# Constants, bias rows and gate weights moved to the middle of the program, first weights in halves, a shorter warm-up

## The chip, the cores and the metric

One Trainium2 chip, eight cores, one launch. Each core computes the output of its own 64 of the 512 positions and repeats the work on keys and values that all positions share. The cores exchange nothing. The metric is the device time of the slowest core, in microseconds (us).

## The reference

One decoder layer on x (512 positions, 1024 columns), all in fp32, cut to what the change touches:

```python
shift, scl, gate = jnp.split(c @ w_ada + b_ada, 3, axis=-1)
h = x * (1 + scl[:, None]) + shift[:, None]
qa, ka, va, za, qb, kvb, gb, zb = jnp.split(h @ w_in, IN_OFFSETS, axis=-1)
...
bias = bias_tbl[:, :, t5_bucket(dist * dist_scale)]      # rel_bias, 32 buckets x 16 heads
logits = jnp.where(mask, logits + bias[:, :, None], NEG)  # dilated and sparse attention
...
gt = sigmoid(gb);  o_b = gt[0] * o_cmp + gt[1] * o_slc + gt[2] * o_win
y = jnp.concatenate([o_a * silu(za), o_b * silu(zb)], axis=-1) @ w_out
return layer_norm(ALPHA * x + (1 + gate[:, None]) * y, ln_g, ln_b)
```

## The kernel before

All large inputs come as one stream of 78 pieces of 128 x 1024 fp32 (512 KB; an `x` piece is 256 KB), in the order of the table `STREAM`, each loaded by one DMA of SP's queue (`load(n)`, L374 to L378). The first nine have a place of their own, the others go round 15 slots: piece n waits until piece n-15 is used. Stage one needs, for each block k of 128 input columns, four pieces: `ash` and `asc` (rows of w_ada for shift and scale), `p1` (the first 1024 columns of w_in: keys and values of the sparse mixer, half of the dilated mixer's keys) and `x`.

For block k, VectorE reduces `ash` and `asc` against c (L623) to the shift and scale of 128 columns. ScalarE (L531) makes the modulated input from `x` twice: rounded (`h_hi`) and whole (`h_full`). GpSimd (L448) forms the rest `h_lo`. ScalarE (L475) and VectorE (L613) split the weights the same way into `w_hi` and a low part. TensorE then adds three products, hi x hi, lo x hi and hi x lo, each of four matmuls of 256 columns (L872) and six of 512 (L876), into all eight PSUM banks. I call these three products of one k a group; there are eight groups, k = 0 to 7.

After the groups TensorE makes the remaining dilated keys in two pieces `ka` (`project_keys`, L838 to L840, a threesome of matmuls for each k), and in the middle of the second one the queries (`project_q`, L922, 32 records) and their transposition (`turn_q`, L936), then the gate products (L953), then 13 units of scores (L988), value projections, transpositions `turn` (L1010), compression (L1065), z (L922) and so on to the output (L1169).

The bias: `consts` (34 rows of 592 values: one-hot buckets and the bias table, 78.6 KB) is loaded by ScalarE's queue at the start. TensorE multiplies the two (L862, L863), VectorE copies the 16 x 576 result (L640), SP writes it to memory (L391, `row_out`), and in the middle of the program ScalarE's queue reads it back skewed into `tb` (L363). ScalarE (L480) and GpSimd (L453) each shift a part of `tb`; the first scores are added to it by VectorE (L706).

Before stage one TensorE runs warm-up matmuls on ones (L850) in three lots: 3, then c spread to all partitions (L857), then 9, then the bias products, then 28. The fifth value bank of group 0 waits for the copy of the bias rows.

Of the kernel before, what the change touches and what calls it, by code (L numbers as in the profile page):

```python
# [60 lines left out]
WARM = 3, 9, 28  # L61
# [49 lines left out]
def build(nc, stream, xo_in, xres_in, cols_in, crow, bgate, gbw_in, w2_in, ln_g, ln_b, consts, rows, out):  # L111
    with ExitStack() as ctx:
# [73 lines left out]
        c_row = pt[0:1, 5 * SEQ:5 * SEQ + D]  # L186
        hid_rows = h_full[:, 0:2 * CMP_HID]
        onehot, rel = pt[0:N_B + 2, 0:TROW], pt[0:N_B + 2, TROW:TROW + 16]
# [39 lines left out]

        small_in, c_in, own_in, gbw_sem, late_in = (sem(n) for n in ("small_in", "c_in", "own_in", "gbw_in", "late_in"))
# [72 lines left out]
        def part_free(eng, n):  # L302

            if n == PT_SLOT:
                eng.wait_ge(row_out, 16)
            elif RING.index(n) >= NHI:
                piece_used(eng, RING[RING.index(n) - NHI])
# [160 lines left out]
        def _(act):  # L468
            act.dma_start(cols[:, :], cols_in).then_inc(small_in, 16)
            act.dma_start(pt[0:N_B + 2, 0:TROW + 16], consts).then_inc(small_in, 16)  # L470
# [65 lines left out]
            for k in range(KT):  # L536
                split_hi(k)
                src = landed(act, ("x", k))[:, 0:SEQ]
                act.wait_ge(ada_set, 2 * k + 2)
                scaled(hhv[:, k, :], src, k).then_inc(hh_set, 1)  # L540
                if k >= 2:
# [3 lines left out]
            values_b(0)  # L545
            values_b(1)
# [4 lines left out]
            split_hi(KA[1])  # L551
            keys_hi(4, 4, ka_done, 1)
            bias_rows(act, 0)
# [45 lines left out]
        def _(dve):  # L599
# [29 lines left out]
            dve.wait_ge(small_in, 32)  # L629
# [204 lines left out]
        def _(pe):  # L834
# [26 lines left out]
            pe.wait_ge(small_in, 32)  # L861
            mm(ps[0:16, 0:512], rel, onehot[:, 0:512], start=True, stop=True)  # L862
            mm(ps[0:16, 512:TROW], rel, onehot[:, 512:TROW], start=True, stop=True).then_inc(row_mm, 1)  # L863
            warm_up(WARM[2])

# [12 lines left out]
            for k in range(KT - 1):  # L878

                pe.wait_ge(hh_set, k + 1)  # L880
                pe.wait_ge(hi_set, k + 1)
                for which_w, which_h in ((0, 0), (1, 0), (0, 1)):
# [4 lines left out]
                    for b in P1_BANKS:  # L887
                        first = k == 0 and not which_w and not which_h
                        if first and b == 1:

                            pe.wait_ge(row_set, 1)
# [13 lines left out]
            def project_keys(m):  # L905
# [13 lines left out]
            def own_rows(b, k, piece):  # L919
# [4 lines left out]
                return ins  # L924

# [13 lines left out]
            def turn_q():  # L939

                pe.wait_ge(consts_set, 3)
                pe.wait_ge(bt_set, 1)
# [175 lines left out]
            for i in range(NU):  # L1118
# [6 lines left out]
                elif i < 8:  # L1125
                    compress1(i - 1)
                    turn(i - 2)
# [9 lines left out]
                elif i == 10:  # L1137
                    project_z(2)
# [3 lines left out]
                    values_br(1)  # L1142
                    project_z(3)
                else:
                    project_z(2 * i - 18)
                    turn(i - 2)
                    project_z(2 * i - 17)
            values_a(0)
            turn(NU - 2)
# [153 lines left out]
```

## Time and profile before

| | us |
|---|---|
| median of 3 runs | 163.36 (163.26 to 163.76) |
| the profiled execution | 163.84 |
| its span on the slowest core (core 3) | 162.0 |
| spans of the eight cores | 157.8 to 162.0 |

The profiled execution's time is 1.84 us more than its longest span; that is what lies around the program. The profile shows each engine's instructions with start and duration; PE is TensorE's matmuls, PEld its weight loads, DVE VectorE, ACT ScalarE, POOL GpSimd, SPq and ACTq the DMA issues of SP and ScalarE. An fp32 matmul on ones leaves two records.

### The profile page before, as it was taken

What the parts mean: (1) busy time and instruction counts of PE and PEld (TensorE: products, weight loads), DVE (VectorE), ACT (ScalarE), POOL (GpSimd) and SP (SyncE); (2) the same over time, 40 slices, a digit from 0 to 9 for tenths busy, and PEclk for the clock granted to TensorE, in tenths of its full rate; (3) what the DMA queues carried; (4) which work ended last, traced back from release to release, by engine and by line L of the source; (5) the groups of instructions that cost most, each with busy time, mean ns of one, the idle gap of its engine ahead of it and who ended that gap; (6) DMA issues with size and microseconds to landing.
All of it is one profiled execution on the core that took longest, in us unless ns stands there. A gap on an engine that the chain in (4) does not pass through costs nothing.

```text
span 162.0 us, 2435 instructions; the slowest of 8 cores (157.8 to 162.0 us)
## 1 busy us (share of the span) xinstructions
PE 154.3 (95%) x940; PEld 111.1 (69%) x940; DVE 87.4 (54%) x155; ACT 57.7 (36%) x91; POOL 25.9 (16%) x31
## 2 busy tenths in 40 slices
PE   6999999999999999999999999999999999999940
PEld 4568998888888888885367768586674635476720
DVE  0059367569666452596002436399863963563084
ACT  3224161453364162612036615034275344044100
POOL 6003030311332130000041410915000000000000
PEclk9999999999999999999999999999999999999996
DMA  5899999996899999999921999999999999600001
GB/s 126 254 253 290 296 328 326 307 329 266 282 286 290 304 337 355 354 323 321 301 81 66 348 306 314 314 333 338 339 377 368 286 358 306 179 0 4 0 2 65
DMA packets 13219, 41.76 MB, mean 258 GB/s; under 512 B 1636, under 2 KB 2148, under 8 KB 13208
## 3 DMA queue, kind: packets, MB, share of 16 engines
q1 hardware_dynamic: 12452, 40.39, 77.3%
q10 hardware_dynamic: 756, 1.22, 2.6%
q8 instruction: 7, 0.11, 0.3%
q14 instruction: 4, 0.03, 0.1%
HBM read 41.31 MB, written 0.30 MB: 257 GB/s over the span
## 4 chain that ended last, share of the span: by engine, by line
PE 94%; DVE 3%; POOL 0%; issue 0%; DVEq 0%; POOLq 0%
PE ps L876 21%; PE ps L850 9%; PE ps L922 9%; PE ps L838 7%; PE ps L872 7%; PE ps L840 7%; PE ps L839 7%; PE ps L1065 5%; PE ps L1010 4%; PE ps L1169 3%; PE ps L1027 2%; PE ps L857 2%; PE ps L988 2%; PE ps L1041 1%; PE ps L971 1%; PE ps L862 1%
## 5 line engine op out<-in xcount | busy, mean ns | idle before, releaser
L448 POOL TENSOR_TENSOR h_lo<-h_full,h_hi 128x512 fp32r<-128x512 f32 x8 | 10.7, 1338 | 45.3 <-ACT h_full L531 45.3
L850 PEld LDWEIGHTS ps<-ones 128*128 128x128 f32 x80 | 14.4, 282 | 3.1 <-issue 1.7
L850 PE MATMUL ps<-ones 128*128 128x128 f32 x80 | 15.2, 374 | 1.4 <-POOL ones L419 1.4
L489 ACT ACTIVATE lg<-lg,small 128x512 f32<-128x512 f32 x12 | 8.7, 723 | 20.1 <-DVE small L706 20.0
L613 DVE TENSOR_TENSOR raw_lo<-raw,w_hi 128x1024 fp32r<-128x1024 f32 x8 | 10.7, 1340 | 8.8 <-ACT w_hi L475 8.8
L922 PE MATMUL ps<-raw,ho 128*64 128x512 f32 x64 | 15.2, 602 | 0.0
L706 DVE CUSTOM_DVE_ANT_0 lg<-ps,tb 128x512 f32<-128x512 f32 x12 | 8.2, 690 | 11.2 <-PE ps L988 6.3
L838 PE MATMUL ps<-w_hi,h_hi 128*128 128x512 f32 x32 | 13.2, 414 | 0.0
L876 PE MATMUL ps<-h_lo,w_hi 128*128 128x512 f32 x48 | 13.2, 393 | 0.0
L840 PE MATMUL ps<-w_hi,h_lo 128*128 128x512 f32 x32 | 12.5, 392 | 0.0
L839 PE MATMUL ps<-raw_lo,h_hi 128*128 128x512 f32 x32 | 12.5, 390 | 0.0
L876 PE MATMUL ps<-h_hi,w_hi 128*128 128x512 f32 x48 | 12.4, 393 | 0.0
L475 ACT ACTIVATE w_hi<-raw 128x1024 fp32r<-128x1024 f32 x11 | 11.7, 1060 | 1.9 <-DMA raw<-in_stream 1.8
L531 ACT ACTIVATE h_hi<-raw,small 128x512 fp32r<-128x512 f32 x6 | 4.9, 820 | 20.1 <-DVE small L623 20.1
L753 DVE SCALAR_TENSOR_TENSOR c_bc<-raw,cols,c_bc 128x1024 f32<-128x1024 f32 x7 | 11.1, 1589 | 0.2
L442 POOL TENSOR_TENSOR raw_lo<-raw,w_hi 128x1024 fp32r<-128x1024 f32 x3 | 7.9, 2647 | 13.9 <-ACT w_hi L475 13.9
L876 PE MATMUL ps<-h_hi,raw_lo 128*128 128x512 f32 x36 | 10.1, 393 | 0.0
L876 PEld LDWEIGHTS ps<-h_lo,w_hi 128*128 128x128 f32 x48 | 8.6, 189 | 1.4
L876 PEld LDWEIGHTS ps<-h_hi,w_hi 128*128 128x128 f32 x48 | 8.5, 189 | 1.4
L623 DVE CUSTOM_DVE_ANT_0 raw<-raw,c_bc,small 128x1024 f32<-128x1024 f32 x6 | 7.7, 1279 | 3.1 <-DMA raw<-in_stream 3.1
L1010 PEld LDWEIGHTS ps<-ident,lg 128*128 128x128 f32 x48 | 5.3, 140 | 5.2 <-issue 4.8
L922 PEld LDWEIGHTS ps<-raw,ho 128*64 128x64 f32 x64 | 4.1, 136 | 6.9 <-issue 6.6
(176 smaller groups left out, 261.3 us busy)
## 6 DMA issues: line engine op xcount, KB each, us to landing
raw<-in_stream SPq DMA_DIRECT2D x63, 512.0 KB, 10.8
before_kt<-in_stream SPq DMA_DIRECT2D x4, 512.0 KB, 8.2
tb<-in_stream SPq DMA_DIRECT2D x3, 512.0 KB, 14.0
raw<-in_stream SPq DMA_DIRECT2D x6, 256.0 KB, 16.1
tb<-bias_rows ACTq DMA_DIRECT2D x4, 272.0 KB, 9.7
before_kt<-in_stream SPq DMA_DIRECT2D x1, 256.0 KB, 9.7
tb<-in_stream SPq DMA_DIRECT2D x1, 256.0 KB, 13.6
lg<-in_xo SPq DMA_DIRECT2D x1, 256.0 KB, 7.6
```

Of the source, the lines that this page charges most:

```text
L448: nc.gpsimd.tensor_tensor(hlv[:, k, :], h_full[:, SEQ * (k % 2):SEQ * (k % 2) + SEQ], hhv[:, k, :].bitcast(F32), ALU.subtract).then_inc(hl ...
L475: nc.scalar.activation(part(0, n), src, ACT.Copy).then_inc(hi_set, 1)
L613: nc.vector.tensor_tensor(part(1, n), src, part(0, n).bitcast(F32), ALU.subtract).then_inc(lo_dve, 1)
L753: nc.vector.scalar_tensor_tensor(out=gacc[:, :], in0=src, scalar=c_col[:, m:m + 1], in1=gacc[:, :], op0=ALU.mult, op1=ALU.add).then_inc(ga ...
L838: mm(dst, ah, bh, start=start, stop=False, skip_group_check=True)
L839: mm(dst, ah, bl, start=False, stop=False, skip_group_check=True)
L840: return mm(dst, al, bh, start=False, stop=stop, skip_group_check=True)
L850: mm(bank(WARM_BANK, 0, P), ones[:, :], ones[:, :], start=True, stop=True)
L872: ins = mm(bank(b, 256 * t, 256), h[:, k, o:o + P], w[:, 512:768], start=start and t == 0, stop=stop, skip_group_check=True)
L876: return mm(bank(b), w[:, o:o + P], h[:, k, :], start=start, stop=stop, skip_group_check=True)
L922: ins = mm(bank(b)[OWN * half:OWN * half + OWN, :], HO[:, k, :], piece[:, 512 * half:512 * half + 512], start=k == 0, stop=k == KT - 1)
L1010: ins = nc.tensor.transpose(bank(T_BANK, P * m, P), lg[:, o + P * m:o + P * m + P], ident[:, :])
```

## The change

SP's queue: the bias constants come on it after piece `p1` of k = 2 (they were on ScalarE's queue at the start); the gate weights `gbw` come after `p1` of k = 7 (they were after `p1` of k = 1); in k = 0 the piece `x` comes ahead of `p1`, and that `p1` is loaded in two halves with a semaphore each. ScalarE splits the first half as soon as it is there, and group 0 begins with the four banks that need only it. The warm-up is 3 and 19 in place of 3, 9 and 28. The bias products are made in the middle of the second `ka` piece, just ahead of the queries; VectorE's copy follows its block sums; the write of the rows to memory moves to ScalarE's queue, right ahead of the reads. In the units, `turn` of unit i-2 comes ahead of a compression or a z product that it followed.

```diff
-WARM = 3, 9, 28
+WARM = 3, 19
...
-    STREAM += [(u, _k) for u in (("ash", "p1", "x", "asc") if _k else ("ash", "asc", "p1", "x"))]
+    STREAM += [(u, _k) for u in (("ash", "p1", "x", "asc") if _k else ("ash", "asc", "x", "p1"))]
...
             def load(n):
...
-                cols_of = slice(0, SEQ if STREAM[n][0] == "x" else PC)
+                if STREAM[n] == ("p1", 0):
+                    sp.dma_start(slot(n)[:, 0:SEQ], stream[n][:, 0:SEQ]).then_inc(half_in, 16)
+                cols_of = slice(SEQ if STREAM[n] == ("p1", 0) else 0, SEQ if STREAM[n][0] == "x" else PC)
...
-                if n == PLACE["p1", 1]:
+                if n == PLACE["p1", 2]:
+                    sp.dma_start(table, consts).then_inc(consts_in, 16)
+                if n == PLACE["p1", KT - 1]:
                     sp.dma_start(gbw, gbw_in).then_inc(gbw_sem, 16)
-                if n == PLACE["p1", KT - 1]:
                     sp.dma_start(xo, xo_in).then_inc(own_in, 16)
-                if n == 13:
-
-                    sp.wait_ge(row_set, 1)
-                    sp.dma_start(rows, trow).then_inc(row_out, 16)
...
             act.dma_start(cols[:, :], cols_in).then_inc(small_in, 16)
-            act.dma_start(pt[0:N_B + 2, 0:TROW + 16], consts).then_inc(small_in, 16)
...
             split_hi(KA[0])
             values_b(0)
+            split_hi(KA[1])
             values_b(1)
...
-            split_hi(KA[1])
             keys_hi(4, 4, ka_done, 1)
+            act.wait_ge(row_set, 1)
+            act.dma_start(rows, trow).then_inc(row_out, 16)
             bias_rows(act, 0)
             split_hi(VA[0])
             queries_y()
...
-                    dve.wait_ge(row_mm, 1)
-                    nc.vector.tensor_copy(trow, ps[0:16, 0:TROW]).then_inc(row_set, 1)
...
             split_lo(KA[0])
-            keys_lo(2, 2)
-            keys_lo(3, 3)
             split_lo(KA[1])
             blocks_of(0)
             blocks_of(1)
+            dve.wait_ge(row_mm, 1)
+            nc.vector.tensor_copy(trow, ps[0:16, 0:TROW]).then_inc(row_set, 1)
+            keys_lo(2, 2)
+            keys_lo(3, 3)
...
                     if m == 1 and k == KT // 2:
+                        bias_row_products()
                         project_q()
...
                 elif i < 8:
+                    turn(i - 2)
                     compress1(i - 1)
-                    turn(i - 2)
                     compress1(i)
```

Two places in the order. The first is ScalarE between the last key copy of the first `ka` piece and the copy of the queries, before:

```order
L503 ACTIVATE ka<-ps 128x512 [waits ka_done]
L363 DMA tb<-bias_rows 32x4x544 [waits hf_set,ada_set,hh_set,w_used,row_out]
L363 DMA tb<-bias_rows 32x4x544
L475 ACTIVATE w_hi<-raw 128x1024 [waits w_used,raw_in3]
L513 ACTIVATE h_full<-ps 128x512 [waits hl_set,q_done]
```

and in the changed kernel:

```order
L508 ACTIVATE ka<-ps 128x512 [waits ka_done]
L562 DMA bias_rows<-pt 16x576 [waits row_set]
L363 DMA tb<-bias_rows 32x4x544 [waits hf_set,ada_set,hh_set,w_used,row_out]
L363 DMA tb<-bias_rows 32x4x544
L480 ACTIVATE w_hi<-raw 128x1024 [waits w_used,raw_in3]
L518 ACTIVATE h_full<-ps 128x512 [waits hl_set,q_done]
```

The write and its landing (`row_out`) now stand ahead of the copy of the queries. The second place is TensorE from its start to the low product of group 0, in the changed kernel:

```order
L860 MATMUL ps<-ones 128x128 x19
L881 MATMUL ps<-h_hi,w_hi 128x512 [waits hi_half,hh_set]
L881 MATMUL ps<-h_hi,w_hi 128x512 x3
L877 MATMUL ps<-w_hi,h_hi 128x256 [waits hi_set]
L877 MATMUL ps<-w_hi,h_hi 128x256 x3
L881 MATMUL ps<-h_hi,w_hi 128x512 x2
L877 MATMUL ps<-lo_kt,h_hi 128x256 [waits lo_dve]
```

where it was:

```order
L850 MATMUL ps<-ones 128x128 x9
L862 MATMUL ps<-pt 16x512 [waits small_in]
L863 MATMUL ps<-pt 16x64
L850 MATMUL ps<-ones 128x128 x28
L872 MATMUL ps<-w_hi,h_hi 128x256 [waits hi_set,hh_set]
```

The bias products and 18 of the 37 later warm-up matmuls are gone from here, and group 0 begins with banks 0 to 3.

## Rows read from the trace of the kernel before

**Rows 1.** The page, busy time of the engines on core 3.
```profile
PE 154.3 (95%) x940; PEld 111.1 (69%) x940; DVE 87.4 (54%) x155; ACT 57.7 (36%) x91; POOL 25.9 (16%) x31
```
**Rows 2.** Spans of the cores.
```profile
core 1: 160.4 us, clock 0.992
...
core 3: 162.0 us, clock 0.990
...
core 6: 157.8 us, clock 0.986
```
**Rows 3.** Timeline of PE, core 3, start: start us, us, what.
```profile
6.70 4.21 PE L850 MATMUL ps<-ones 128*128 128x128 f32 x18
...
12.87 9.34 PE L850 MATMUL ps<-ones 128*128 128x128 f32 x56
```
**Rows 4.** Timeline of PE, core 5, start.
```profile
10.29 1.03 PE L862 MATMUL ps<-pt 34*16 34x512 f32 x2
11.16 0.27 PE L863 MATMUL ps<-pt 34*16 34x64 f32 x2
```
**Rows 5.** Warm-up matmuls (L850) of core 3 in two stretches: PE busy us (records).
```profile
13.00:18.80 5.80, 5.80 (x28) 1.00 0.97 295
18.80:21.90 3.10, 3.10 (x29) 1.00 0.96 266
```
**Rows 6.** The chain that ended last, core 3: one product of a group.
```profile
24.06 0.47 PE ps L872 x4
24.53 1.39 PE ps L876 x6
```
**Rows 7.** Timeline of core 1 around group 7 and the queries; idle time in brackets.
```profile
56.84 1.28 DVE L623 CUSTOM_DVE_ANT_0 raw<-raw,c_bc,small 128x1024 f32<-128x1024 f32 x1 [1.04 <-DMA raw<-in_stream]
...
58.23 0.82 ACT L531 ACTIVATE h_hi<-raw,small 128x512 fp32r<-128x512 f32 x1 [3.76 <-DVE small L623]
...
59.10 0.73 PE L872 MATMUL ps<-w_hi,h_hi 128*128 128x256 f32 x4 [0.68 <-ACT h_hi L531]
...
73.36 7.09 PE L922 MATMUL ps<-raw,ho 128*64 128x512 f32 x32
```
**Rows 8.** Timeline of core 3, the same places.
```profile
57.39 0.82 ACT L531 ACTIVATE h_hi<-raw,small 128x512 fp32r<-128x512 f32 x1 [4.00 <-DVE small L623]
...
74.91 7.09 PE L922 MATMUL ps<-raw,ho 128*64 128x512 f32 x32
```
**Rows 9.** Timeline of core 1, start: constants, row copy, second block.
```profile
9.42 0.17 DVE L630 TENSOR_SCALAR small<-cols 128x8 f32<-128x8 f32 x1 [8.55 <-DMA pt<-in_consts]
...
15.24 0.74 DVE L640 COPY pt<-ps 16x576 f32<-16x576 f32 x1
...
22.50 0.82 ACT L531 ACTIVATE h_hi<-tb,small 128x512 fp32r<-128x512 f32 x1 [4.76 <-DVE small L623]
```
**Rows 10.** Timeline of core 1, the way of the bias rows and who needs what.
```profile
70.97 1.00 ACTq L363 DMA_DIRECT2D tb<-bias_rows  x2
...
80.50 0.60 ACT L513 ACTIVATE h_full<-ps 128x512 f32<-128x512 f32 x1 [5.71 <-PE ps L922]
...
81.34 1.89 POOL L453 COPY tb<-tb 32x2048 f32<-32x2048 f32 x1 [20.14 <-DMA tb<-bias_rows]
...
81.88 0.60 PE L936 MATMUL ps<-ident,h_full 128*128 128x128 f32 x4
...
85.19 1.92 ACT L480 ACTIVATE tb<-tb 32x2048 f32<-32x2048 f32 x1
...
90.00 2.38 POOL L442 TENSOR_TENSOR raw_lo<-raw,w_hi 128x1024 fp32r<-128x1024 f32 x1 [2.38 <-ACT w_hi L475]
...
94.19 0.50 PE L838 MATMUL ps<-w_hi,h_hi 128*128 128x512 f32 x1
```
**Rows 11.** DMA issues of core 1: KB each, us from issue to landing.
```profile
out<-after_h SPq DMA_DIRECT2D x2, 128.0 KB, 1.8
```
**Rows 12.** The page, one group of ScalarE on core 3: busy us, mean ns.
```profile
L475 ACT ACTIVATE w_hi<-raw 128x1024 fp32r<-128x1024 f32 x11 | 11.7, 1060 | 1.9 <-DMA raw<-in_stream 1.8
```

More of the change, by code:

```diff
@@ L185, in build @@
         gacc = c_bc
-        c_row = pt[0:1, 5 * SEQ:5 * SEQ + D]
+        c_row = pt[0:1, 6 * SEQ:6 * SEQ + D]
         hid_rows = h_full[:, 0:2 * CMP_HID]
-        onehot, rel = pt[0:N_B + 2, 0:TROW], pt[0:N_B + 2, TROW:TROW + 16]
+        table = pt[0:N_B + 2, 2112:2112 + TROW + 16]
+        onehot, rel = table[:, 0:TROW], table[:, TROW:TROW + 16]
         gbw = pt[:, 1024:1024 + KT * 24]
@@ L227, in build @@
         P1_BANKS = (4, 5, 6, 7, 2, 3, 1, 0)
+        consts_in, half_in, hi_half = (sem(n) for n in ("consts_in", "half_in", "hi_half"))
         small_in, c_in, own_in, gbw_sem, late_in = (sem(n) for n in ("small_in", "c_in", "own_in", "gbw_in", "late_in"))
@@ L302, in part_free @@
         def part_free(eng, n):
-            if n == PT_SLOT:
-                eng.wait_ge(row_out, 16)
-            elif RING.index(n) >= NHI:
+            if n != PT_SLOT and RING.index(n) >= NHI:
                 piece_used(eng, RING[RING.index(n) - NHI])
@@ L469, in _, with split_hi_halves @@
             act.dma_start(cols[:, :], cols_in).then_inc(small_in, 16)
-            act.dma_start(pt[0:N_B + 2, 0:TROW + 16], consts).then_inc(small_in, 16)
+            def split_hi_halves():
+                dst, src = part(0, 0), slot(PLACE["p1", 0])
+                act.wait_ge(half_in, 16)
+                nc.scalar.activation(dst[:, 0:SEQ], src[:, 0:SEQ], ACT.Copy).then_inc(hi_half, 1)
+                landed(act, ("p1", 0))
+                nc.scalar.activation(dst[:, SEQ:PC], src[:, SEQ:PC], ACT.Copy).then_inc(hi_set, 1)
             def split_hi(n):
@@ L536, in _ @@
             for k in range(KT):
-                split_hi(k)
+                if k:
+                    split_hi(k)
                 src = landed(act, ("x", k))[:, 0:SEQ]
@@ L540, in _ @@
                 scaled(hhv[:, k, :], src, k).then_inc(hh_set, 1)
+                if k == 0:
+                    split_hi_halves()
                 if k >= 2:
@@ L859, in _ @@
             warm_up(WARM[1])
[L861 to L864, printed above, removed]
             def key_value_products(b, k, which_w, which_h, start, stop):
@@ L880, in _ @@
                 pe.wait_ge(hh_set, k + 1)
-                pe.wait_ge(hi_set, k + 1)
+                if k:
+                    pe.wait_ge(hi_set, k + 1)
                 for which_w, which_h in ((0, 0), (1, 0), (0, 1)):
@@ L886, in _ @@
                         pe.wait_ge(hl_set, k + 1)
[L887 to L891, printed above, removed]
+                    first = k == 0 and not which_w and not which_h
+                    if first:
+                        pe.wait_ge(hi_half, 1)
+                    for b in range(8) if first else P1_BANKS:
+                        if first and b == 4:
+                            pe.wait_ge(hi_set, 1)
                         ins = key_value_products(b, k, which_w, which_h, first, False)
@@ L924, in own_rows, with bias_row_products @@
                 return ins
+            def bias_row_products():
+                pe.wait_ge(consts_in, 16)
+                pe.wait_ge(bt_set, 2)
+                mm(ps[0:16, 0:512], rel, onehot[:, 0:512], start=True, stop=True)
+                mm(ps[0:16, 512:TROW], rel, onehot[:, 512:TROW], start=True, stop=True).then_inc(row_mm, 1)
             def project_q():
@@ L941, in turn_q @@
                 pe.wait_ge(consts_set, 3)
-                pe.wait_ge(bt_set, 1)
+                pe.wait_ge(row_set, 1)
                 pe.wait_ge(yq_set, 1)
@@ L1142, in _ @@
                     values_br(1)
+                    project_z(2)
                     project_z(3)
                 else:
+                    turn(i - 2)
                     project_z(2 * i - 18)
-                    turn(i - 2)
                     project_z(2 * i - 17)
+            turn(NU - 2)
             values_a(0)
-            turn(NU - 2)
             values_a(1)
```

3 lines of the change are left out of this document (1 added, 2 removed).

## The prediction

> **What bounds the kernel now.** I read the page first: TensorE is busy 95% of the span [rows 1], so on each core the time is the moment at which group 0 starts, the matmuls behind it, and the holes between them. The spans come next: they differ by 4.2 us between cores that run the same program, core 3 the slowest at 162.0 us and core 6 the fastest at 157.8 [rows 2]. The timelines say why, and there are two reasons.
>
> Core 3 starts group 0 late. Its last 28 warm-up matmuls run from 12.87 to 22.2 us [rows 3]. Their own pace tells the clock: 28 records in 5.8 us, then 29 in 3.1 us [rows 5], so TensorE went from its lower level (1.2 GHz) to its upper one (2.4 GHz) near 18.8 us. The PEclk column prints 1.00 in both rows; the matmuls' pace is what shows the level. Once started, core 3 never waits until its queries begin at 74.91 us [rows 8].
>
> Core 1 is another case. It starts earlier, but before group 7 TensorE waits 0.68 us for ScalarE's input, ScalarE has waited for VectorE, and VectorE for 1.04 us for a stream piece [rows 7]. So core 1 is bound by the landing of the last pieces of stage one, and its queries start at 73.36 us. From there to the end both cores need the same: 162.0 - 74.91 = 87.1 and 160.4 - 73.36 = 87.0 us. The slowest core after the change is the one whose queries start last; this is the number to forecast.
>
> **The change, part by part.**
>
> The warm-up. It starts at 6.70 us [rows 3] and is now 19 matmuls of two records. At the lower pace a record takes 5.8 / 28 = 0.21 us, at the upper one 3.1 / 29 = 0.11 us, so it ends between 6.7 + 38 x 0.11 = 10.8 and 6.7 + 38 x 0.21 = 14.6 us, against 22.2 now on core 3. This frees core 3 from its late start, 7 us or more of it. What is late next is the input. Core 3's rounded input for group 7 is complete at 57.39 + 0.82 = 58.2 us [rows 8]. On core 1 group 7 began 0.05 us behind that (59.10 against 59.05) and the queries 14.26 us after it (73.36 - 59.10) [rows 7]. With core 3's input as it is, its queries could start at 58.26 + 14.26 = 72.5 us, which is 2.4 us earlier than now. On core 1 an earlier TensorE brings nothing, as group 7's pieces land when they land: all bytes that were ahead of the last `asc` still are. The constants and the gate weights only change places ahead of it.
>
> The first block. `x` ahead of `p1`, `p1` in halves, and constants no longer awaited by VectorE, whose first work stood until 9.42 us for them on core 1 [rows 9]: group 0 can start up to 2 us earlier there, and group 1's input, complete at 22.50 + 0.82 = 23.3 us [rows 9], comes a little earlier with 175 KB less ahead of it. All of this lies ahead of the wait at group 7 and costs or gains nothing at the end. A group is three products of 0.47 + 1.39 = 1.86 us, 5.6 us [rows 6], so group 1 at 23.3 us leads to group 7 at 23.3 + 6 x 5.6 = 56.9 us, and it starts at 59.1: this is 2.2 us of cover for whatever is lost early.
>
> The bias products. They were ahead of group 0, where TensorE had to wait anyway. Now they stand between the second `ka` piece and the queries, with nothing to hide them. Core 5 shows them at the upper pace: from 10.29 to 11.16 + 0.27 = 11.4 us, **1.1 us** [rows 4]. This is added on every core. Their inputs are early: the constants land with block 3, the block sums were done before.
>
> The way of the bias rows. I count from the start of the queries, Q. VectorE copies the rows in 0.74 us [rows 9], so ScalarE's queue can issue the write at about Q + 1.0. Behind the write's landing stand, on that queue, two reads (1.0 us of issue [rows 10]), a weight split (1.06 us [rows 12]) and then the copy of the queries. That copy started at Q + 7.1 (80.50 - 73.36) and TensorE's transposition needed it 0.8 us after it was done (81.88 against 81.10) [rows 7, 10]. So the copy may start at Q + 7.9, and the write may take 7.9 - 1.0 - 1.0 - 1.1 = 4.8 us; every microsecond beyond is one of TensorE. No row shows such a write in that place. Its bounds are the output's 1.8 us with an idle stream [rows 11] and the reads' 81.34 - 70.97 = 10.4 us with a full one [rows 10]. I take 5.2, below the middle, as the stream is full then but 36 KB is a fifteenth of what the two reads carry: a stall of **0.4 us**. The ends are 0 and 5.6 us.
>
> The reads then go out at Q + 6.2 instead of Q - 2.4. They were awaited at Q + 11.8 (85.19) [rows 10]. GpSimd's low part, three steps behind them, was done at 92.4 us, 1.8 us before TensorE took it at 94.19 [rows 10]. So they may land until Q + 13.6, 7.4 us after issue. The stream is nearly idle in these microseconds, since its slots are full, and I cost this at nothing. If the stream is busy, its price is below.
>
> `turn` ahead of a compression or z product: the matmuls are the same, TensorE never waits there now, and each `turn` comes one piece (about 1 us) earlier. Nothing. The halves of `p1` add one DMA issue on SP: nothing.
>
> The sum. Core 1: 160.4 + 1.1 + 0.4 = 161.9 us. Core 3: 162.0 - 2.4 + 1.1 + 0.4 = 161.1 us. The slowest is then core 1, 0.1 us below the 162.0 of now. With the 1.84 us around the program this execution would take 163.7 us instead of 163.84. That execution is 0.5 us over the median, so I apply the difference to the median: 163.36 - 0.1 = **163.3 us**. A measurement of this kernel can tell some 0.3% (0.5 us) from no change, so this is no change.
>
> **Rivals.**
>
> *The last pieces land earlier (faster).* The constants were fetched in the stream's first microseconds, and VectorE saw them only at 9.42 us [rows 9], 8 us after issue; if that long transfer held up stream pieces on the same DMA engines and the delay lasted to group 7, moving it may take away core 1's 1.04 us wait [rows 7]. Then core 1 is at 160.9 and core 3, at 161.1, is the slowest: 163.36 - 0.9 = **162.5 us**. If no core waits, all are like core 6, 157.8 + 1.5 = 159.3: 160.7 us. Against it: the same bytes still go ahead of group 7. The Trainium skill ("DMA: Bandwidth & Descriptors", why a DMA increments its semaphore by 16) says that a copy goes to the lowest-numbered engines, as many as divide its rows up to 16; for 34 rows that is two, whichever queue issues it. By that rule the same two engines would fall behind at block 3 instead of block 0, and group 7 would gain nothing; no row here shows single engines.
>
> *The bias rows come late (slower).* Place: ScalarE's queue, then GpSimd. If the stream is still full when the reads go out, they take the 10.4 us of now [rows 10] and land at Q + 16.6, 3.0 us past the deadline. The point from which it decides is 4.8 us for the write and 7.4 us for the reads. Half of it, 1.5 us, gives **164.8 us**, all of it 166.3. For it: every hop was hidden behind 50 us before. Against: the stream's slots are full by then.
>
> *The clock falls in a hole (slower or the same).* Group 0 now ends near 13 + 5.6 = 18.6 us and group 1's input is there at 21 to 23.3: a hole of 3 to 5 us that the long warm-up filled. Core 3 ran at the lower pace for at least 5.8 us [rows 5] before it rose; the same again loses 2.9 us of work, of which 2.2 are covered: +0.7 us, **164.0 us**. A whole group at the lower pace costs 5.6 - 2.2 = 3.4 us. The Trainium skill ("TensorE: Matmul & The Clock Gate", why this matters for your kernels) warns that an idle gap between bursts of matmuls puts the engine back to the lower clock; by it this rival is what happens, but the row shows that most of its price falls where there is cover.
>
> *The change does not do what it says:* if group 0 waits for its inputs until 18 us or so, cores with a late clock still gain as above; this is inside the forecast.
>
> **How the numbers follow.** Forecast 0.40 (of it 0.08 faster, 0.22 the same, 0.10 slower, for landings differ between executions by about the 1 us seen between cores 1 and 3); last pieces earlier 0.28 (0.27 faster, 0.01 same); bias rows late 0.20 (0.01 same, 0.19 slower); clock 0.12 (0.06 same, 0.06 slower). Sum: faster 0.35, same 0.30, slower 0.35. The range reaches from 161.8 (most of the faster case) to 164.9 us (half of the late rows' price); the forecast's own range is 162.8 to 163.9.
>
> **What would show it.** Right: group 0 starts at 11 to 15 us on all cores; group 7 waits on several cores with VectorE waiting for a stream piece ahead of it; queries start near 74.5 us on core 1 and no later on the others; the two bias products sit ahead of them; 87 us plus at most 0.5 follow. Wrong: queries starting below 73 us on every core (first rival), TensorE waiting at the transposition of the queries for more than 1 us or at the value projection of unit 2 (second), matmuls of group 1 at half pace and group 7 without a wait (third).

## Result, and the profile after the change

The changed kernel took 164.64 us in the median of 20 runs, against 163.58 us for the kernel before on the same chip: a ratio of 1.0055 (95% interval 1.0032 to 1.0078). It is slower by about half a per cent, where I had forecast 163.3 us and no change. The profiled execution took 164.90 us with a span of 162.8 us. In two further series on other chips the changed kernel stood at 1.0012 (0.9975 to 1.0049) and 1.0007 (0.9975 to 1.0039), so the loss is near the edge of what can be told. Ratios, shares and means over executions leave out the few executions that were over 1.5% longer than the fastest or had one die at a lower clock, so a ratio is not quite that of the two medians. The parts that make up the difference can be told better than the difference itself.

The spans and mean granted clocks by core; core 1 is the slowest now:

```profile
core 0: 159.7 us, clock 0.983
core 1: 162.8 us, clock 0.971
core 2: 158.8 us, clock 0.989
core 3: 160.8 us, clock 0.990
core 4: 158.7 us, clock 0.994
core 5: 161.3 us, clock 0.979
core 6: 161.6 us, clock 0.977
core 7: 160.2 us, clock 0.983
```

From the page of core 1, TensorE's busy time and the clock in 40 slices:

```profile
PE 149.4 (92%) x904; PEld 106.2 (65%) x904; DVE 88.4 (54%) x155; ACT 57.3 (35%) x92; POOL 25.8 (16%) x31
...
PEclk9999996999999995999999999999999999999996
```

TensorE is busy 92% instead of 95% [rows 1]: it starts earlier and waits more. The two digits 6 and 5 are new. The timeline of core 1 shows the places (start, length, instruction, idle time before it and what ended it):

```profile
6.70 6.07 PE L860 MATMUL ps<-ones 128*128 128x128 f32 x38
13.04 1.17 PE L881 MATMUL ps<-h_hi,w_hi 128*128 128x512 f32 x4 [0.28 <-ACT w_hi L473]
...
22.23 0.74 PE L877 MATMUL ps<-w_hi,h_hi 128*128 128x256 f32 x4 [3.34 <-ACT h_hi L536]
...
60.44 0.74 PE L877 MATMUL ps<-w_hi,h_hi 128*128 128x256 f32 x4 [1.96 <-ACT h_hi L536]
...
75.94 1.03 PE L938 MATMUL ps<-pt 34*16 34x512 f32 x2
76.80 0.27 PE L939 MATMUL ps<-pt 34*16 34x64 f32 x2
77.01 1.51 PE L930 MATMUL ps<-raw,ho 128*64 128x512 f32 x6
```

Group 0 starts at 13.04 us; over the eight cores it is 12.5 to 13.4 us, against 17.6 to 22.0 before. TensorE then waits 3.34 us for group 1's input and 1.96 us for group 7's, and its queries start at 77.01 us, against 73.36 before [rows 7]. ScalarE and VectorE of core 1 around group 7's input:

```profile
58.18 1.28 DVE L633 CUSTOM_DVE_ANT_0 raw<-raw,c_bc,small 128x1024 f32<-128x1024 f32 x1 [1.89 <-DMA raw<-in_stream]
...
59.57 0.81 ACT L536 ACTIVATE h_hi<-raw,small 128x512 fp32r<-128x512 f32 x1 [4.61 <-DVE small L633]
```

As before [rows 7], VectorE waits for a stream piece, ScalarE for VectorE and TensorE for ScalarE. What follows the holes shows in the windows of core 1 (stretch, its length, TensorE's busy time and records, granted clock, DMA share, GB/s):

```profile
23.70:27.10 3.40, 3.40 (x11) 0.51 1.03 365
27.10:32.00 4.90, 4.90 (x28) 1.00 1.01 320
59.00:61.20 2.20, 0.76 (x5) 1.00 1.01 365
61.20:64.60 3.40, 3.40 (x12) 0.50 1.02 352
64.60:72.00 7.40, 7.40 (x36) 1.00 0.99 325
```

Behind both holes the granted clock is at half, the lower level of 1.2 GHz, for 3.4 us. Only 12 matmuls are recorded in the second such stretch, where core 6, whose group 7 began as late (60.41 us) but behind a hole of 1.27 us, has 19 at the full clock:

```profile
60.40:63.80 3.40, 3.27 (x19) 1.00 0.91 339
```

This separates two prices. On core 6 group 7 starts at 60.41 and the queries at 75.73 us, 15.3 us later. On core 1 it is 77.01 - 60.44 = 16.6 us. Before it was 14.26 us. So the bias products add 1.1 us on each, and the fallen clock 1.2 us more on core 1. Half pace for 3.4 us would lose 1.7 us by itself; that less arrives fits the 0.45 us by which a core that waited for group 7's input was slower behind it anyway (before, 14.26 us on core 1 against 74.91 - 61.09 = 13.82 on core 3, which started group 7 at 61.09 us), but no run separates this.

After the queries' start core 1 needs 162.8 - 77.01 = 85.8 us, against 87.0 before. The turns (four transpositions each) are the first candidate; the moved bias rows are the other. Before, on core 1:

```profile
119.67 1.08 PE L1065 MATMUL ps<-raw,blk 128*64 128x256 f32 x8
120.69 0.66 PE L1010 MATMUL ps<-ident,lg 128*128 128x128 f32 x4
121.27 1.08 PE L1065 MATMUL ps<-raw,blk 128*64 128x256 f32 x8
122.29 1.09 PE L971 MATMUL ps<-ka,qa 64*64 64x512 f32 x8
```

and after:

```profile
122.58 0.60 PE L1025 MATMUL ps<-ident,lg 128*128 128x128 f32 x4
123.11 1.95 PE L1080 MATMUL ps<-raw,blk 128*64 128x256 f32 x16
...
124.99 1.09 PE L986 MATMUL ps<-ka,qa 64*64 64x512 f32 x8
```

The same 20 matmuls take 122.29 - 119.67 = 2.62 us when the transpositions stand between the two compressions, and 124.99 - 122.58 = 2.41 us when they stand ahead. That is 0.21 us for each of the three compression places. Before the change, one compression place begins 9.68 us after the one ahead of it (100.32, 110.00 and 119.67 us), and after it 9.36 us (103.87, 113.23 and 122.58 us), so a place is worth 0.32 us with what stands around it: 0.1 us more than within the 20 matmuls. Three of them make about 0.95 us; the three pairs of z products and the last pair of value products, whose turns moved too, bring the other 0.3 us together.

### The profile page after: what moved, and what is told of

The parts are those of the page before. It is cut to its first block, busy times and chain, and to the rows that moved or that the text cites. A ratio compares the mean times of both kernels' runs of the same rounds, so it can differ in the third digit from the quotient of the medians.

```text
span 162.8 us, 2365 instructions; the slowest of 8 cores (158.7 to 162.8 us)
## 1 busy us (share of the span) xinstructions
PE 149.4 (92%) x904; PEld 106.2 (65%) x904; DVE 88.4 (54%) x155; ACT 57.3 (35%) x92; POOL 25.8 (16%) x31
## 4 chain that ended last, share of the span: by engine, by line
PE 70%; DMA 17%; SPq 5%; DVE 4%; ACT 1%; issue 1%; DVEq 0%; ACTq 0%
PE ps L881 12%; DMA raw<-in_stream 9%; PE ps L930 9%; DMA tb<-in_stream 8%; PE ps L848 7%; PE ps L850 7%; PE ps L849 7%; PE ps L1080 5%; PE ps L877 4%; PE ps L1025 4%; SPq L380 4%; PE ps L1184 3%; PE ps L1042 2%; PE ps L1003 2%; PE ps L1056 1%; PE ps L986 1%
## 5 line engine op out<-in xcount | busy, mean ns | idle before, releaser
L881 PE MATMUL ps<-h_hi,w_hi 128*128 128x512 f32 x48 | 14.2, 433 | 0.3 <-ACT w_hi L473 0.3
L850 PE MATMUL ps<-w_hi,h_lo 128*128 128x512 f32 x32 | 12.5, 392 | 0.0
L849 PE MATMUL ps<-raw_lo,h_hi 128*128 128x512 f32 x32 | 12.5, 390 | 0.0
L877 PE MATMUL ps<-w_hi,h_hi 128*128 128x256 f32 x32 | 5.7, 300 | 5.4 <-ACT h_hi L536 5.3
L881 PEld LDWEIGHTS ps<-h_hi,w_hi 128*128 128x128 f32 x48 | 9.1, 203 | 2.0 <-issue 0.4
L877 PEld LDWEIGHTS ps<-w_hi,h_hi 128*128 128x128 f32 x32 | 4.4, 188 | 8.0 <-ACT h_hi L536 7.8
L860 PEld LDWEIGHTS ps<-ones 128*128 128x128 f32 x44 | 7.2, 259 | 2.9 <-issue 1.5
L860 PE MATMUL ps<-ones 128*128 128x128 f32 x44 | 7.7, 350 | 1.4 <-POOL ones L418 1.4
```

Source lines behind the costliest of these rows:

```text
L849: mm(dst, ah, bl, start=False, stop=False, skip_group_check=True)
L850: return mm(dst, al, bh, start=False, stop=stop, skip_group_check=True)
L860: mm(bank(WARM_BANK, 0, P), ones[:, :], ones[:, :], start=True, stop=True)
L877: ins = mm(bank(b, 256 * t, 256), h[:, k, o:o + P], w[:, 512:768], start=start and t == 0, stop=stop, skip_group_check=True)
L881: return mm(bank(b), w[:, o:o + P], h[:, k, :], start=start, stop=stop, skip_group_check=True)
```

## The experiments

Four theories had to be told apart. **Landing:** stage one is bound by the last pieces' landing on some cores, so an early start gives them nothing and the bias products come on top. **Stream order:** the constants' and the gate weights' new places make these pieces land later. **Clock:** the short warm-up leaves holes behind which the clock falls. **Turns:** the new order behind the queries gives 1.2 us back. The runs stand in five series, each on another chip (the expectations say "call" for a series). Ratios are to the kernel before on the same chip. A "core's landing" below is the moment when its group 7 input (h_hi) is complete.

### First series: the parts of the change, one by one

Here the kernel before took 163.35 us.

**Constants on ScalarE's queue at the start** (the changed kernel otherwise):
```
-                if n == PLACE["p1", 2]:
-                    sp.dma_start(table, consts).then_inc(consts_in, 16)
...
+            act.dma_start(table, consts).then_inc(consts_in, 16)
```


> The changed kernel, but the bias constants are loaded by ScalarE's queue at the start again; the products stay in the middle. Theory 1 (the constants on SP's queue hold up the pieces behind them, block 2 first, and this lasts to group 7): the rounded input of block 2 is ready near 24 to 25 us on the fast cores as before the change (26.3 now), that of block 7 near 57 us in the mean of the cores (58.6 now, 56.5 before the change), the slowest core's queries start about 1.5 us earlier than the 77.0 of the changed kernel; time ratio to before about 0.997. Theory 2 (more pieces are read at once since no core's slots are held any more, so the last pieces are late whatever the order): block 2 is earlier, block 7 stays at 58 us or later, ratio about 1.005. Theory 3 (clock falls in the holes between groups): ratio falls only as far as the holes of 1.5 us and more go.

Measured: 163.70 us, ratio 1.0045 (1.0013 to 1.0077). Landing on the mean of the cores 58.3 us, against 58.6 in the changed kernel's profile. Theory 1, that the constants on SP's queue are what holds up the pieces, had asked for 0.997, outside this interval.

**Gate weights behind the second ka piece:**
```
+                if n == PLACE["ka", 1]:
+                    sp.dma_start(gbw, gbw_in).then_inc(gbw_sem, 16)
                 if n == PLACE["p1", KT - 1]:
-                    sp.dma_start(gbw, gbw_in).then_inc(gbw_sem, 16)
                     sp.dma_start(xo, xo_in).then_inc(own_in, 16)
```


> The changed kernel, but the gate weights come behind the second ka piece instead of ahead of the last x and asc. Theory 1b (their 128 short packets are what makes the last asc late): the input of block 7 is ready 0.5 to 1.5 us earlier than in the changed kernel, holes before group 7 shrink from 1.1 to 2.4 us to under 1 us, ratio about 1.000. Theory 2 (reading ahead): the last asc moves by 0.3 us, what 96 KB take at 300 GB/s, ratio about 1.004.

Measured: 163.55 us, ratio 0.9994 (0.9961 to 1.0027), mean landing 57.8 us. One profile's mean landing tells little: the changed kernel itself showed 58.6, 57.0 and 58.5 us in its three.

**A longer warm-up:** `WARM = 3, 37` instead of `3, 19`.

> The changed kernel with a warm-up of 3 and 37 matmuls, so group 0 starts at about 17 us instead of 13. Theory 3 (holes ahead of groups 1 and 2 let the clock fall and cost the time): no stretch at the lower clock before the end of stage one except behind the hole at group 7, the ratio falls to about 1.000. Theories 1 and 2: the holes ahead of groups 1 and 2 go, the one at group 7 stays, the queries of the slowest core start within 0.5 us of now and the ratio stays at 1.004 to 1.006.

Measured: 163.85 us, ratio 1.0030 (0.9994 to 1.0066). In the profile no core's clock fell, but the holes ahead of group 7 stayed, 1.3 to 1.95 us on five cores.

**The new order of the turns alone, in the kernel before:**
```
-                    compress1(i - 1)
                     turn(i - 2)
+                    compress1(i - 1)
                     compress1(i)
```
and likewise for the z products and the last value products.

> The kernel before with one part of the change alone, the transpositions of a unit ahead of the compression or z product. In the changed kernel's trace the stretch from the start of the queries to the end is 85.8 us on core 1 instead of 87.0. If the new order of the transpositions is the cause, this kernel has that stretch at 85.8 us on every core and a ratio of 0.993 (1.2 us less). If the moved bias rows or other parts are the cause, the stretch stays at 87.0 and the ratio at 1.000.

Measured: 162.54 us, ratio 0.9959 (0.9927 to 0.9991), and on each core 85.8 us from the queries to the end (85.9 on one). So the turns are worth 1.2 us behind the queries on every core, and the move of the bias rows, which this kernel does not make, has no part in it. The whole time fell by 0.7 us only; the 0.993 that 1.2 us would make lies at the edge of the interval. The other three runs don't separate from one another, since their intervals overlap, and the changed kernel itself was not among them.

### Second series: a chip that grants 0.81

Here the kernel before took 168.78 us, 5 us more than elsewhere. Windows of core 0 in the run with turns and warm-up (third below) show what is different here:

```profile
17.00:24.80 7.80, 7.80 (x49) 1.00 0.99 310
24.90:64.60 39.70, 39.70 (x193) 0.81 0.97 308
64.70:69.00 4.30, 4.30 (x21) 1.00 1.03 330
69.20:80.20 11.00, 11.00 (x43) 0.81 0.94 303
```

From 24.9 to 64.6 us the granted clock is 0.81 and TensorE has no idle time. From 25 to 60 us the same holds for all eight cores of this run, at 0.81 to 0.85: here stage one is bound by TensorE. It is a third level beside 1.2 and 2.4 GHz. The Trainium skill ("TensorE: Matmul & The Clock Gate", seeing it yourself) tells of this 13/16 as a current limit that takes a whole die when several of its cores run dense matmuls. The value agrees with the 0.81 here, but on the chips of the other series the same program ran on all cores at a mean of 0.98 to 0.99 of the clock. Whether it was this chip or the moment, one series cannot show.

**The changed kernel with the turns put back:**

> The changed kernel with every turn put back between the two compressions and between the two z products. Theory (two products of one shape in a row save time, each turn between them costs 0.1 us or more): after the queries' start 87.0 us follow on a core that waits nowhere, 1.2 more than the changed kernel's 85.8; 165.8 us, ratio to before 1.013. Rival, that the 1.2 us came from another part of the change (the constants' new place, the bias rows): 85.8 stays, ratio 1.0055.

Measured: 165.67 us, ratio 0.9803 (0.9747 to 0.9858). From the queries to the end 87.0 us on core 0 and 87.2 to 87.3 on cores 1 to 3; on the same chip the kernel with the bias products twice, whose turns are the changed kernel's, needs 85.8 to 85.9 on these four cores. On them the clock is full behind the queries in both runs; on cores 4 to 7, and in the run with turns and warm-up, it is not everywhere, and the stretch is longer. The term agrees. The ratio does not, as the clock moved everything else.

**The kernel before with its last warm-up cut:** `WARM = 3, 9, 10` instead of `3, 9, 28`.

> The kernel before with its last warm-up cut from 28 matmuls to 10 and nothing else: TensorE starts group 0 early, as in the changed kernel, while the stream keeps its old order. Theory A (an early start makes all cores read at once, and so the last pieces land later): the input of group 7 is complete at 58 to 60 us on most cores, TensorE waits ahead of group 7 on nearly all, slowest queries start at 74.5 or later, ratio 1.00. Theory B (what is late is late because the constants and gate weights were moved in the stream): input of group 7 at 56.5 us on mean as in the before, slowest queries at 73.5, ratio 0.993.

Measured: 166.35 us, ratio 0.9829 (0.9779 to 0.9880). Neither theory had expected it: where 0.81 is granted, an early start pays 1.7%.

**Turns and a better-shaped warm-up in the kernel before:** the order above and `WARM = 3, 22, 10`.

> The kernel before with the new order of the turns, and its warm-up as 3, 22 and 10 matmuls instead of 3, 9 and 28: the last part, which starts late where VectorE sees the constants late, is short, and the part ahead of it is long enough that the clock is up on every core. Theory: no core starts group 0 after 18.5 us, slowest queries at 74.0 at most (bound by the landing), 85.8 us after them, 161.8 us, ratio 0.990. Rival, that the late clock of single cores costs nothing at the end since landing binds others just as late: same as with the turns alone, ratio 0.996.

Measured: 165.13 us, ratio 0.9760 (0.9709 to 0.9810).

**The bias products twice,** in the changed kernel:
```
             def bias_row_products():
...
+                mm(ps[0:16, 0:512], rel, onehot[:, 0:512], start=True, stop=True)
+                mm(ps[0:16, 512:TROW], rel, onehot[:, 512:TROW], start=True, stop=True)
                 mm(ps[0:16, 0:512], rel, onehot[:, 0:512], start=True, stop=True)
```


> The changed kernel with its two bias products issued twice in the new place (the second pair overwrites the first with the same values). Theory (nothing hides them there): 1.07 us more, between the second ka piece's first half and the queries, ratio to before 1.012. Rival (TensorE waits for something else at the queries anyway): no more than 0.3 us, ratio 1.006.

Measured: 166.16 us, ratio 0.9809 (0.9757 to 0.9861). The changed kernel with one of its costs doubled is 1.9% faster than the kernel before here. The changed kernel itself was not run on this chip, but both of its variants with a cost added are faster than the kernel before. So the sign of the change goes with the clock that is granted in stage one. The windows above name the reason: TensorE rather than the landing binds there.

### Third series: a full clock again

The kernel before took 162.91 us.

> The changed kernel itself, unchanged, beside the others of this call. Where the cores are granted a full clock behind the warm-up, theory (landing binds stage one) expects 1.005 of before, as measured first. Where they are granted 0.81 for long stretches of stage one, as in the call with the bias products twice, TensorE itself binds stage one, so the early start and the turns pay: ratio 0.98. A rival for that case is that the late clock of single cores in the before is all of it: then the early start alone and this kernel are equal within 0.3%.

The changed kernel: 162.98 us, ratio 1.0012 (0.9975 to 1.0049), less than the 1.005 that was expected.

> The kernel before with its last warm-up cut from 28 matmuls to 10, again, to see it with the clock that this call's cores are granted. With a full clock: theory (landing binds) expects TensorE waiting ahead of group 7 on most cores, slowest queries at 74 to 75 us, ratio 0.998 to 1.00; the rival (the constants' and gate weights' new place is what makes the changed kernel's last pieces late) expects slowest queries at 73.5 and 0.993. With 0.81 granted in stage one: 0.985.

The short warm-up alone: 163.49 us, ratio 1.0004 (0.9969 to 1.0039). This settles the question of the early start. Its spans by core:

```profile
core 0: 160.5 us, clock 0.994
core 1: 155.8 us, clock 0.995
core 2: 156.4 us, clock 0.995
core 3: 159.3 us, clock 0.988
core 4: 159.9 us, clock 0.978
core 5: 156.6 us, clock 0.987
core 6: 160.9 us, clock 0.990
core 7: 156.6 us, clock 0.987
```

In each pair (cores 0 and 1, 2 and 3, and so on) one core is 2.9 to 4.7 us ahead of the other. The timelines of core 0 (first two rows) and core 1 (last two) at group 7 and at the queries:

```profile
59.18 0.50 PE L872 MATMUL ps<-w_hi,h_hi 128*128 128x256 f32 x2 [1.34 <-ACT h_hi L531]
...
73.44 1.94 PE L922 MATMUL ps<-raw,ho 128*64 128x512 f32 x8
...
54.49 0.74 PE L872 MATMUL ps<-w_hi,h_hi 128*128 128x256 f32 x4 [0.95 <-ACT h_hi L531]
68.76 6.66 PE L922 MATMUL ps<-raw,ho 128*64 128x512 f32 x30
```

Both wait for their input, but it lands 4.7 us apart. Over the executions of this series:

| kernel | mean span of the earlier core of a pair | of the later core | slowest core |
|---|---|---|---|
| before | 158.5 us | 160.4 us | 161.1 us |
| short warm-up | 156.8 us | 160.3 us | 161.2 us |
| changed | 157.7 us | 160.2 us | 161.0 us |

The short warm-up gives 1.7 us to the core that is early anyway, and nothing to the one that decides. Theory A had expected this without the pairs; the stream's order was not touched here, so theory B's 0.993 is out. Within a pair the spans of one execution go against each other: their correlation, each core taken against its own mean, is -0.90 for this kernel and -0.41 to -0.72 for the kernel before in the four series with a full clock, while cores of different pairs show -0.01 to 0.08. Two cores of a pair thus share something that brings their pieces. That it is the memory's bandwidth is argued, not shown.

> The kernel before with the new order of the turns and the warm-up as 3, 22 and 10 matmuls, again. With a full clock: slowest queries at 74.0, 85.8 us after them, ratio 0.990; rival (the late clock of single cores costs nothing at the end): 0.996, as with the turns alone. With 0.81 granted in stage one: 0.976.

Turns and warm-up in the kernel before: 161.82 us, ratio 0.9908 (0.9876 to 0.9939), which holds the expected 0.990 and not the rival's 0.996. In the profile no core started group 0 after 17.72 us.

**Gate weights late and the longer warm-up** (37), in the changed kernel:

> The changed kernel with its gate weights moved behind the second ka piece and its second warm-up as 37 matmuls instead of 19: both edits that helped it one by one. With a full clock the two add up: 0.6% from the gate weights and 0.25% from the clock that no longer falls in a hole, ratio 0.997. Rival (both act on the same wait ahead of group 7, so they don't add): 1.000. With 0.81 granted in stage one the longer warm-up only delays: 0.98 or more.

Measured: 162.25 us, ratio 0.9931 (0.9897 to 0.9964), below what either theory expected, by more than the sum of the two edits. Beside the changed kernel of this series (1.0012) it is 0.008 lower, or 1.3 us. Since the gate weights alone turn out to be worth 0.0007 in the next series, this is the best sign that the falls of the clock cost time: they almost vanish with the longer warm-up. But no run had the long warm-up alone beside the changed kernel.

### Fourth series: the changed kernel beside its variants

Before: 163.71 us.

> The changed kernel once more, as the reference of this call for the gate weights and the bias products. With a full clock behind the warm-up both theories say 1.001 to 1.0055 of before. What is looked at is the share of cores whose mean granted clock is 0.98 or less (a fall to half of it somewhere): 0.2 to 0.4 of all and two thirds of the slowest ones, none in the before.

The changed kernel: 163.98 us, ratio 1.0007 (0.9975 to 1.0039), at the lower end of the expected 1.001 to 1.0055.

> The changed kernel with the gate weights behind the second ka piece, beside the changed kernel itself this time. Theory A (98 KB directly ahead of the last x and asc pieces delay them, where 98 KB at the second piece did not, since reading later stands still for free slots): input of group 7 0.5 to 0.8 us earlier, ratio to before 0.005 below the changed kernel's. Theory B (landings differ only from chip to chip and execution to execution): the same as the changed kernel within 0.002.

Gate weights late: 163.51 us, ratio 1.0000 (0.9974 to 1.0026). The difference of 0.0007 is theory B's.

> The changed kernel with its two bias products issued twice, beside the changed kernel itself. Theory: 1.07 us more on every core, ratio to before 0.0065 above the changed kernel's. Rival: ScalarE or a transfer sets the start of the queries or what follows, 0.002 or less.

Bias products twice: 165.03 us, ratio 1.0082 (1.0054 to 1.0111), 0.0075 above the changed kernel beside it where 0.0065 was expected. Its core 6 shows them:

```profile
75.91 1.03 PE L938 MATMUL ps<-pt 34*16 34x512 f32 x2
76.78 0.27 PE L939 MATMUL ps<-pt 34*16 34x64 f32 x2
76.89 1.02 PE L940 MATMUL ps<-pt 34*16 34x512 f32 x2
77.75 0.27 PE L941 MATMUL ps<-pt 34*16 34x64 f32 x2
77.95 1.08 PE L930 MATMUL ps<-raw,ho 128*64 128x512 f32 x4
```

Nothing hides them: one pair costs about 1.0 us on every core (16.3 us from group 7 to the queries where the clock stays up, against 15.3).

> The kernel before with the turns ahead, the warm-up as 3, 22 and 10 matmuls, and the gate weights behind the second ka piece; constants and bias products stay early. Theory A expects 0.5 us less on the late cores than with turns and warm-up alone (0.9908), ratio 0.987. Theory B expects 0.991.

Measured: 161.59 us, ratio 0.9877 (0.9835 to 0.9920), an interval that holds both expectations.

The clocks of this series' executions bear on the clock theory. Cores with a mean clock of 0.981 or less, which is what one fall of 3.4 us makes: none with the kernel before, 24% of the cores with the changed kernel and 45% of its slowest cores, where two thirds were expected. In the third series it was 18% and 67%, and in the first measurement of the change, the one with the ratio 1.0055, 39% and 74%. With the warm-up of 37 it was 6% of the cores in the first series and 1% in the third. The profile of the changed kernel here has both cases again. Its timelines at group 7 and at the queries, of core 2 (first two rows), whose clock fell behind group 7's hole, and of core 4 (last two), where it did not fall there:

```profile
59.95 0.74 PE L877 MATMUL ps<-w_hi,h_hi 128*128 128x256 f32 x4 [2.56 <-ACT h_hi L536]
...
76.51 1.08 PE L930 MATMUL ps<-raw,ho 128*64 128x512 f32 x4
...
59.22 0.74 PE L877 MATMUL ps<-w_hi,h_hi 128*128 128x256 f32 x4 [1.16 <-ACT h_hi L536]
...
74.56 0.65 PE L930 MATMUL ps<-raw,ho 128*64 128x512 f32 x2
```

It is 16.6 us on core 2 and 15.3 on core 4: the same 1.2 us apart as in the first profile.

### Fifth series: is the gate weights' place a term?

Before: 163.78 us.

> The kernel before with the turns ahead and the warm-up as 3, 22 and 10 matmuls, as the reference of this call for the next one. 0.991 of before with a full clock; on the cores whose last pieces land late 14.3 us from the input of group 7 to the queries and 85.8 us behind them.

Measured: 162.62 us, ratio 0.9936 (0.9902 to 0.9969). The cores that waited ahead of group 7 need the expected 14.3 us, and 85.8 to 86.0 us behind the queries. The slowest core of the profile, core 5, is another case: its clock fell behind a hole of 2.04 us ahead of group 6, so that group 7 began at 61.61 us, 1.1 us behind its input.

> The same with the gate weights behind the second ka piece. Theory A (98 KB less ahead of the last pieces land them 0.5 us earlier): 0.0035 below the run beside it. Theory B (landings differ only between chips and executions, as the changed kernel's own pair at 1.0007 and 1.0000 says): the same within 0.002.

Measured: 162.20 us, ratio 0.9884 (0.9836 to 0.9931). The difference is 0.005, with intervals that overlap. Moving the gate weights late was the lower one each time it stood beside its partner (0.0007 and 0.005), and it stays open whether it is worth anything.

## Why the prediction was wrong

The number 163.3 us was too low by 1.3 us; the range held the time, but the time did not stay within 0.3% of before. The forecast was a balance, -1.6 us for the late start that goes (162.0 to 160.4 on the slowest core), +1.1 for the bias products, +0.4 for the bias rows. Two steps of it failed and made the forecast too low: the credit for the late start, and the clock behind group 7's hole, put at nothing. A third, the turns at nothing, failed the other way.

*The late start, worth 1.6 us at the slowest core (wrong).* Core 3's 2.4 us were to vanish, and core 1 was to gain nothing from an early TensorE. The rule that I used for core 1, that pieces land when they land, holds for the later core of each pair. The step that failed is the use of core 3's one landing, 58.2 us, as if it belonged to core 3. Which core of a pair is served late differs between executions. In the profiles of the 14 experiments with a full clock the latest landing was 58.8 to 60.5 us, whatever the kernel, and 59.6 to 60.5 us in the six that keep the old stream order or change only its gate weights. In the profile of the changed kernel it was 60.4 us, on core 1. So the profile before, at 59.0 us, was taken with landings on the early side, and I read them as the kernel's. What the early start is worth by itself the short warm-up shows: ratio 1.0004 (0.9969 to 1.0039), with a mean slowest span of 161.2 us against 161.1. The credit was 1.6 us and the runs give none.

*The first block costs or gains nothing at the end (wrong).* TensorE waits more often, and the 2.2 us of cover were meant to absorb what a fallen clock costs behind group 0. They do: core 5's clock fell only there. But I looked for the fall in that hole alone. Once TensorE runs ahead of the stream it also waits ahead of group 7, on all eight cores by 1.07 to 2.39 us, and there a fall has no cover left. It came on cores 0, 1 and 7. The rival had the mechanism, with a loss of up to 2.9 us against 2.2 covered and a chance of 0.12. Its place and price were wrong; it costs 1.2 us behind group 7. The Trainium skill ("TensorE: Matmul & The Clock Gate", why this matters for your kernels) warns of idle gaps between bursts. The rows here agree that the falls come behind holes, though not behind every one (1.93 us on core 0 with a fall, 1.52 us on core 5 without), and I had set its weight too low by asking only where there is cover. Part of this remains argued: on the slowest core a fall and a late landing come together, and filling the warm-up took nearly all falls away in the first series but left a ratio of 1.0030.

*The bias products, 1.1 us (right).* 1.07 us on core 1, about 1.0 us more on each core when they are doubled, and then 0.0075 of the time.

*The way of the bias rows, 0.4 us (right in sign, small).* On core 1 the write was issued by 78.2 us and the next read at 82.26 us, so it landed within 4.1 us instead of the 5.2 that I took, and below the deadline of 4.8:

```profile
77.89 0.33 ACTq L562 DMA_DIRECT2D bias_rows<-pt  x1
82.26 0.80 ACTq L363 DMA_DIRECT2D tb<-bias_rows  x2
```

TensorE waited 0.5 us at the transposition on core 4 and 0.2 us on core 2. None of these was the slowest core, so the term is zero at the end of this profile. It isn't zero always: in the run with the constants on ScalarE's queue the slowest core waited 0.39 us there, and in the second run with the gate weights late core 1 waited 1.28 us, as the write took 5.8 us. The rival with late bias rows did not come.

*The turns, "nothing" (wrong).* They gave 1.2 us back. I had compared the matmuls' number and inputs but not what stands beside what.

*The sum.* Core 1 now, in the same terms: 1.4 us from the later landing (60.4 against 59.0), 1.1 from the bias products, 1.2 from the clock, 1.2 back from the turns: 160.4 + 1.4 + 1.1 + 1.2 - 1.2 = 162.9 us, and 162.8 was measured. Taken over executions, the landing drops out as a term of the change, and so does the early start: what stays is 1.1 - 1.2 = -0.1 us on a slowest core whose clock stayed up, and +1.1 us on one whose clock fell behind the last hole. How much of this reaches the end can be bounded from the spans of all cores. With 1.2 us taken off each core whose clock fell, the mean slowest span of the changed kernel would be 161.6 instead of 162.4 us in the first measurement, 160.5 instead of 161.0 in the third series and 161.3 instead of 161.6 in the fourth. That is 0.3 to 0.8 us, and an upper bound, since falls in earlier holes mostly had cover. An estimate for the change is then at most +0.2 to +0.7 us, or 1.001 to 1.004, beside the measured 1.0055, 1.0012 and 1.0007. It has the right sign, and it gives the first measurement the largest share; why that chip lost half a per cent and the two others almost nothing stays open in part.

That the forecast came as close as it did is luck: a credit of 1.6 us that isn't there, and 1.2 us of the turns that I didn't see, nearly cancel.

## The version that beats both

The kernel before with the turns ahead and `WARM = 3, 22, 10` is faster than the kernel before on three chips: ratios 0.9908 (0.9876 to 0.9939) and 0.9936 (0.9902 to 0.9969) with a full clock, and 0.9760 (0.9709 to 0.9810) where 0.81 was granted. On the one chip where the changed kernel ran beside it, it stood at 0.9908 against 1.0012. With the gate weights late it stood at 0.9877 and 0.9884. It keeps the bias products where TensorE waits anyway. What its warm-up adds to the turns is not separated: the turns alone stood at 0.9959 (0.9927 to 0.9991) on another chip, and the short warm-up alone at 1.0004. Nor is it quite free of falls of the clock: none in the third series, 4% of the cores in the fifth.

## What to carry to other kernels

Look at which cores the time comes from, in several executions, before costing an earlier start. Here it went wholly to the core of a pair that was early already, and where the clock was granted at 0.81 it was worth 1.7%. Work that stands in a hole of TensorE was free here, and the same work moved behind the hole cost its full length. A TensorE that is ahead of its stream can lose its clock in every hole; it pays in the last one, where a fallen clock has nothing left to hide it.

## What the runs showed of the hardware that I had not expected

- Within a pair of cores 2k and 2k+1 the spans go against each other, as if the two shared the speed of their streams, with a correlation of -0.90 in the kernel with the short warm-up.
- Four transpositions between two compressions cost 0.21 us more than the same four ahead of both. The second order has one change from one kind of matmul to another less; where the 0.21 us go inside TensorE no row shows.
- The length of a hole alone does not tell whether the clock falls: behind a hole of 1.76 us it fell (core 0 of the changed kernel in the fourth series), behind one of 2.63 us it did not (core 6 of the short warm-up in the third). A fall behind the last hole, with no cover left, cost 1.2 us.
- In one series, on a chip of its own, 0.81 was granted for most of stage one, where the other series had the full clock for the same kernel. The kernel before took 168.78 us there instead of 162.9 to 163.8.
